# Head of a hybrid decoder block: input rows loaded first and transposed chunk by chunk, first weight unit in pieces

**Profile.** The page is one execution under the profiler, slowest core; times in us unless marked ns, Lnnn a source line. Parts: engine busy times, 40 slices in busy tenths (PEclk is TensorE's granted clock), DMA queues, the critical chain, the costliest instruction groups (busy, mean ns, idle before and its releaser), DMA issues.

```text
span 1416.6 us, 19760 instructions
## 1 busy us (share of the span) xinstructions
PE 1389.3 (98%) x6583; PEld 1154.8 (82%) x6583; DVE 1246.5 (88%) x959; ACT 1055.2 (74%) x779; POOL 402.8 (28%) x233
## 2 busy tenths in 40 slices
PE   7999999999999999999999999999999999999996
PEld 6877888878888888888888888888888888888884
DVE  5534647499999999999999999999999999999996
ACT  5234334488888888888888888888888888888875
POOL 0000001067433333333333333333333333333332
PEclk9999999999999999999999999999999999999998
DMA  8311423389999999999999999999999999999993
GB/s 312 106 38 60 134 75 123 124 305 367 385 388 383 382 380 383 379 380 374 380 378 384 375 382 381 380 378 383 382 379 382 383 387 381 383 383 381 383 358 131
DMA packets 80135, 453.73 MB, mean 320 GB/s; under 512 B 12825, under 2 KB 13089, under 8 KB 31852
## 3 DMA queue, kind: packets, MB, share of 16 engines
q1 hardware_dynamic: 68968, 432.55, 77.5%
q0 software_dynamic: 10016, 17.44, 4.8%
q10 hardware_dynamic: 1124, 3.38, 0.7%
HBM read 447.60 MB, written 22.59 MB: 332 GB/s over the span
## 4 chain that ended last, share of the span: by engine, by line
PE 93%; DVE 4%; ACT 2%; DMA 1%; issue 1%; DVEq 0%; ACTq 0%
PE ps L1947 16%; PE ps L1952 16%; PE ps L1948 16%; PE ps L1905 8%; PE ps L1907 8%; PE ps L1913 8%; PE ps L1583 4%; PE ps L1584 4%; PE ps L1591 4%; PE ps L1896 2%; PE ps L1883 2%; DVE wlo L1103 1%; PE ps L1686 1%; DVE wlo L1112 1%; PE ps L1717 1%; PE ps L1667 1%
## 5 line engine op out<-in xcount | busy, mean ns | idle before, releaser
L1947 PE MATMUL ps<-whi,xT_hi 128*128 128x512 f32 x992 | 389.4, 393 | 1.7 <-ACT ps L959 1.0
L1948 PE MATMUL ps<-whi,xT_lo 128*128 128x512 f32 x992 | 386.1, 389 | 0.0
L1112 DVE TENSOR_TENSOR wlo<-raw,whi 128x2048 fp32r<-128x2048 f32 x138 | 315.9, 2293 | 45.6 <-ACT whi L752 45.3
L752 ACT ACTIVATE whi<-raw 128x2048 fp32r<-128x2048 f32 x138 | 264.9, 1920 | 90.2 <-PE ps L1952 71.3
L1108 DVE SCALAR_TENSOR_TENSOR wlo<-raw,gffn,whi 128x2048 fp32r<-128x2048 f32 x124 | 311.0, 2551 | 0.9
L1952 PE MATMUL ps<-wlo,xT_hi 128*128 128x512 f32 x992 | 265.6, 389 | 0.0
L750 ACT ACTIVATE whi<-raw,gffn 128x2048 fp32r<-128x2048 f32 x124 | 245.5, 2004 | 9.9 <-PE ps L1952 9.9
L1947 PEld LDWEIGHTS ps<-whi,xT_hi 128*128 128x128 f32 x992 | 186.4, 188 | 40.6 <-ACT ps L959 1.4
L1952 PEld LDWEIGHTS ps<-wlo,xT_hi 128*128 128x128 f32 x992 | 186.2, 188 | 38.6
L1948 PEld LDWEIGHTS ps<-whi,xT_lo 128*128 128x128 f32 x992 | 186.4, 188 | 37.7
L1905 PE MATMUL ps<-whi,actT_hi 128*128 128x512 f32 x496 | 195.9, 395 | 0.0
(11 more groups left out here) (269 smaller groups left out, 1926.2 us busy)
## 6 DMA issues: line engine op xcount, KB each, us to landing
raw<-in_w_gate_up SPq DMA_DIRECT2D x130, 1024.0 KB, 8.6
raw<-in_w_down SPq DMA_DIRECT2D x126, 1024.0 KB, 9.1
raw_a<-in_w_gate_up SPq DMA_DIRECT2D x63, 1024.0 KB, 7.5
raw_b<-in_w_gate_up SPq DMA_DIRECT2D x63, 1024.0 KB, 8.0
raw<-in_w_in SPq DMA_DIRECT2D x14, 1024.0 KB, 5.2
raw<-in_w_out SPq DMA_DIRECT2D x4, 1024.0 KB, 5.0
x<-in_x SPq DMA_DIRECT2D x4, 512.0 KB, 7.4
acc_rows<-x SPq DMA_DIRECT2D x4, 512.0 KB, 5.3
```

Source lines behind the costliest of these rows:

```text
L752: nc.scalar.activation(whi_slot(n), raw_slot(slot_of(n)), ACT.Copy).then_inc(hi_done, 1)
L1112: nc.vector.tensor_tensor(wlo_slot(n), raw_slot(slot_of(n)), whi_slot(n).bitcast(F32), ALU.subtract).then_inc(lo_done, 1)
L1947: mm(ps[:, part, :], xT_hi[:, u, :], w_hi_ap, start=False, stop=False, skip_group_check=True)
L1948: mm(ps[:, part, :], xT_lo[:, u, :], w_hi_ap, start=False, stop=False, skip_group_check=True)
```

**Timings so far.**

| what | value |
|---|---|
| times of three runs | 1418.82, 1418.93, 1420.3 us (median 1418.93) |
| span of the profiled execution | 1416.6 us |
| TensorE matmul busy | 1389.3 us, 98% of the span |
| VectorE, ScalarE busy | 1246.5 us (88%), 1055.2 us (74%) |
| the chain that ended last | TensorE 93%, VectorE 4%, ScalarE 2%, DMA 1% |

**Reference program.**

```python
def rms_norm(x, g):
    y = xf * lax.rsqrt(jnp.mean(xf * xf, axis=-1, keepdims=True) + NORM_EPS)
    return (y * g).astype(x.dtype)

def hybrid_mixer(h, w_in, w_out, pos):
    proj = h @ w_in                     # 512 x 1024 by 1024 x 3584
    rq, rk, rv, rg, aq, ak, av = jnp.split(proj, offsets, axis=-1)
    aq = rotary(aq, pos) * DH ** -0.5   # the first group that the kernel projects
    ...
x = x + hybrid_mixer(rms_norm(x, norm_mix_g[l]), w_in[l], w_out[l], pos)
x = x + moe_ffn(rms_norm(x, norm_ffn_g[l]), ...)    # top 4 of 32 experts
return rms_norm(x, norm_final_g)
```

**Patch.**

- The DMA order on the SyncE queue becomes: rows of chunk 0, unit 0 in two halves with a semaphore each, then the chunks 1 to 3, then unit 1 and on. Before, it was unit 0, the four chunks, unit 1 and on.
- GpSimd builds the identity matrix (a memset and an affine_select), and the 64 KB DMA that brought it is gone.
- Unit 0 is split in four pieces of 128 x 512, each with semaphores, and step 0 waits piece by piece.
- The first four of the eight 128-column blocks of the input are transposed, scaled and split chunk by chunk (128 x 128 at a time): chunk 0 ahead of step 0, chunk c+1 in the middle of step c. The other four blocks are transposed at the start of step 3 and split as 128 x 512.
- ScalarE's order: input of chunk 0, unit 0, chunk 1, the DMA issues, chunk 2, unit 1 (`hi(1)`), chunk 3, the four late blocks, the squares. VectorE's order: chunk 0, unit 0, chunks 1 and 2, `lo(1)`, chunk 3, the late blocks. Before, both split the whole input first, then unit 1, and the squares followed.
- Some semaphores are merged elsewhere, to make room for the new ones.

```diff
-            load(0, 0, mixer_source(0), KU)
-            for c in range(NC):
+            sp.dma_start(x1[:, 0, :], x[0, 0:P, :]).then_inc(x_in[0], 16)
+            for half, landed in ((0, first_half_in), (1, raw_full[0])):
+                sp.dma_start(raw_unit(0, KU)[:, 2 * half:2 * half + 2, :],
+                             mixer_source(0)[:, 2 * half:2 * half + 2, :]).then_inc(landed, 16)
+            for c in range(1, NC):
                 sp.dma_start(x1[:, c, :], x[0, c * P:(c + 1) * P, :]).then_inc(x_in[c], 16)
...
+            nc.gpsimd.memset(probT[:, :], 0.0).then_inc(ident_s, 1)
+            pl.wait_ge(ident_s, 1)
+            nc.gpsimd.affine_select(out=ident, in_=probT[:, 0:P], pattern=[[-1, P]], compare_op=ALU.not_equal, fill=1.0,
+                                    base=0, channel_multiplier=1).then_inc(ident_s, 1)
...
-            act_e.dma_start(cst[:, 0:P], small_d[:, 0:P]).then_inc(cst_in, 16)
-            hi(0)
...
+            def input_hi(c):
+
+                for j in range(KU):
+                    act_e.wait_ge(xT_tr, c * KU + j + 1)
+                    nc.scalar.activation(hT_hi[:, j, c * P:(c + 1) * P], ps[:, 4 + j, c * P:(c + 1) * P], ACT.Copy,
+                                         scale=gmix[:, j:j + 1]).then_inc(hThi_s, 1)
...
+            input_hi(0)
+            for k in range(KU):
+                act_e.wait_ge(first_half_in if k < 2 else raw_full[0], 16)
+                piece = slice(k * UW, (k + 1) * UW)
+                nc.scalar.activation(whi_slot(0)[:, piece], raw_slot(0)[:, piece],
+                                     ACT.Copy).then_inc(first_hi if k < KU - 1 else hi_done, 1)
+            input_hi(1)
             act_e.wait_ge(x_in[NC - 2], 16)
             act_e.dma_start(cst[:, P:C_SMALL], small_d[:, P:C_SMALL]).then_inc(cst_in, 16)
             act_e.dma_start(mix[:, :], mix_d).then_inc(mix_in, 16)
+            input_hi(2)
             act_e.dma_start(slot_table, empty_d).then_inc(table_cleared, 16)
-            act_e.wait_ge(gmix_in, GAIN_READY)
-            for j in range(KD):
-                act_e.wait_ge(xT_tr, j + 1)
-                nc.scalar.activation(hT_hi[:, j, :], ps[:, HEAD_BANK[j], :], ACT.Copy,
-                                     scale=gmix[:, j:j + 1]).then_inc(hThi_s, 1)
             hi(1)
-
+            input_hi(3)
+            for j in range(KU, KD):
+                act_e.wait_ge(xT_tr, EARLY + j - KU + 1)
+                nc.scalar.activation(hT_hi[:, j, :], ps[:, j, :], ACT.Copy, scale=gmix[:, j:j + 1]).then_inc(hThi_s, 1)
             for c in range(NC):
-                act_e.wait_ge(x_in[c], 16)
-                nc.scalar.activation(squares0[:, c, :], x1[:, c, :], ACT.Square,
-                                     accum_out=small[:, 0, c:c + 1]).then_inc(sq, 1)
+                input_square(c)
...
+            input_lo(0)
+            for k in range(KU):
+                v.wait_ge(*((first_hi, k + 1) if k < KU - 1 else (hi_done, 1)))
+                piece = slice(k * UW, (k + 1) * UW)
+                nc.vector.tensor_tensor(wlo_slot(0)[:, piece], raw_slot(0)[:, piece], whi_slot(0)[:, piece].bitcast(F32),
+                                        ALU.subtract).then_inc(first_lo if k < KU - 1 else lo_done, 1)
+            input_lo(1)
+            input_lo(2)
+            lo(1)
+            input_lo(3)
+            for j in range(KU, KD):
+                v.wait_ge(hThi_s, EARLY + j - KU + 1)
...
+            def early_input(c):
+
                 pe.wait_ge(x_in[c], 16)
-                for j in range(KD - 1):
-                    transpose_input(j, c)
+                for j in range(KU):
+                    nc.tensor.transpose(ps[:, 4 + j, c * P:(c + 1) * P], x1[:, c, j * P:(j + 1) * P],
+                                        ident).then_inc(xT_tr, 1)
+
+            def late_input(j):
+
+                for c in range(NC):
+                    last = nc.tensor.transpose(ps[:, j, c * P:(c + 1) * P], x1[:, c, j * P:(j + 1) * P], ident)
+                last.then_inc(xT_tr, 1)
+
+            early_input(0)
...
                 elif b < NC:
-                    pe.wait_ge(hTlo_s, KU + b)
-                elif b == NC:
-                    pe.wait_ge(hTlo_s, KD)
+                    pe.wait_ge(hTlo_s, b * KU + KU)
+                if b == NC - 1:
+                    for j in range(KU, KD):
+                        late_input(j)
...
-                                  between=last_input if b == 0 else (lambda: transpose_cat(H - 1)) if b == 8 * NG - 1 else None)
+                                  ready=((lambda k: pe.wait_ge(hTlo_s, k + 1)) if b == 0 else
+                                         (lambda k: pe.wait_ge(hTlo_s, EARLY + k + 1)) if b == NC else None),
+                                  between=(lambda: early_input(b + 1)) if b < NC - 1 else (lambda: transpose_cat(H - 1)) if b == 8 * NG - 1 else None,
+                                  by_piece=b == 0)
```

More of the change, by code:

```diff
@@ L323, in build @@
     hi_done, lo_done = sem("hi_done"), sem("lo_done")
+    first_half_in, first_hi, first_lo = sem("first_unit_half_in"), sem("first_unit_hi"), sem("first_unit_lo")
+    ident_s = sem("identity_built")
     used = sem("units_used")
@@ L327, in build @@
     GAIN_IN, GAIN_TURNED, GAIN_READY = 16, 17, 18
-    slots_in, pairs_tok, ones_s = sem("slots_in"), sem("pair_tokens"), sem("ones_ready")
+    slots_in, rows_s, ones_s = sem("slots_in"), sem("entry_then_pair_rows"), sem("ones_ready")
     has_s, pair_tr, idx_first_s = sem("slots_of_expert"), sem("first_rows_product"), sem("first_rows_index")
-    table_cleared, entry_tok, entry_s, entry_out, tab_in = (sem("table_cleared"), sem("entry_tokens"), sem("entries_ready"),
+    table_cleared, entry_s, entry_out, tab_in = (sem("table_cleared"), sem("entries_ready"),
                                                             sem("entries_stored"), sem("table_in"))
@@ L375, in build @@
                                           sem("last_rows_summed"))
-    f_sum, f_sq, f_var, f_root, f_out, stored = (sem("final_sum"), sem("final_squares"), sem("final_variance"),
-                                         sem("final_root"), sem("final_rows"), sem("outputs_stored"))
+    f_sum, f_out, stored = sem("final_sum"), sem("final_rows"), sem("outputs_stored")
+    SQ_FINAL, VAR_FINAL, ROOT_FINAL = 3 * NC, NC + 1, NC + 1
     v_full = [sem(f"over_raw_full{r}") for r in range(RAW)]
@@ L398, in mixer_source @@
         return wout_v[:, g, KU * (1 - part):KU * (1 - part) + KU, :]
-    HEAD_BANK = [4, 5, 6, 7, 1, 2, 3, 4]
+    EARLY = NC * KU
     def raw_slot(r):
@@ L583, in _ @@
             nc.gpsimd.partition_broadcast(br[:, :], br_row[0:1, :]).then_inc(br_s, 1)
-            pl.wait_ge(cst_in, 32)
+            pl.wait_ge(cst_in, 16)
             nc.gpsimd.tensor_copy(tri_r[:, :], cst[:, C_TRI:C_TRI + P]).then_inc(ones_s, 1)
@@ L590, in _ @@
             nc.gpsimd.tensor_copy(entry[:, :, 0].bitcast(U32).rearrange("p (c k) -> p c k", c=NC),
-                                  cst[:, C_ROW:C_ROW + NC].unsqueeze(2).to_broadcast([P, NC, TOPK])).then_inc(entry_tok, 1)
+                                  cst[:, C_ROW:C_ROW + NC].unsqueeze(2).to_broadcast([P, NC, TOPK])).then_inc(rows_s, 1)
             nc.gpsimd.tensor_copy(tab[:, E, 0:1].bitcast(U32), cst[:, C_OFF:C_OFF + 1])
             nc.gpsimd.tensor_copy(pairs[:, :, :, 0], cst[:, C_TOK:C_TOK + NC].unsqueeze(2).to_broadcast([P, NC, E])
-                                  ).then_inc(pairs_tok, 1)
-            pl.wait_ge(pairs_tok, 1)
+                                  ).then_inc(rows_s, 1)
+            pl.wait_ge(rows_s, 2)
             pl.wait_ge(logit_s, NC)
@@ L771, in _, with input_square @@
             act_e.dma_start(gain_rows[0:KD, :], norm_mix_g[0].rearrange("(k p) -> k p", p=P)).then_inc(gmix_in, 16)
-            act_e.dma_start(cst[:, 0:P], small_d[:, 0:P]).then_inc(cst_in, 16)
-            hi(0)
             act_e.wait_ge(gmix_in, GAIN_TURNED)
             nc.scalar.activation(gmix[:, :], ps[:, 0, 0:KD], ACT.Copy).then_inc(gmix_in, 1)
-            act_e.wait_ge(cst_in, 16)
+            act_e.wait_ge(gmix_in, GAIN_READY)
+            def input_hi(c):
[3 more added lines that the diff above has]
+                                         scale=gmix[:, j:j + 1]).then_inc(hThi_s, 1)
+            def input_square(c):
+                act_e.wait_ge(x_in[c], 16)
+                nc.scalar.activation(squares0[:, c, :], x1[:, c, :], ACT.Square,
+                                     accum_out=small[:, 0, c:c + 1]).then_inc(sq, 1)
+            input_hi(0)
[5 more added lines that the diff above has]
+            input_hi(1)
             act_e.wait_ge(x_in[NC - 2], 16)
@@ L798, in cat_hi @@
                 nc.scalar.activation(cat_part(q)[0], ps[:, 4 + q % H, :], ACT.Copy).then_inc(c_hi, 1)
-            act_e.wait_ge(cst_in, 32)
+            act_e.wait_ge(cst_in, 16)
             copied = {AV: avt, RG: rgt, RV: rvt}
@@ L1068, in final_square @@
```

(66 more changed lines are left out.)

**Estimate beforehand.** The prediction took TensorE to bound the kernel almost throughout, so a head delay reaches the end. The first rotation slips from 34.80 to 37.9 us: 1418.9 + 3.1 = 1422.0 us, range 1419.8 to 1424.5.

**Outcome.** Run time went up by 0.56%.

The changed kernel took 1426.43 us (median of runs from 1424.96 to 1430.4) against 1419.01 us: the ratio is 1.0056, 95% interval 1.0041 to 1.0072. Measured again beside the experiments it was 1425.26 against 1419.15 us, ratio 1.0045 (1.0031 to 1.0059). The profiled execution took 1424.96 us, with a span of 1423.1 us against 1416.6. The forecast had the direction and the place; the loss is more than twice the 3.1 us that it summed.

What follows compares the result with a forecast made beforehand.

Steps and rivals of the forecast that it cites:

- the direction: Whole kernel: slower by over 0.2%, chance 0.53; within 0.2% had 0.37, faster by over 0.2% had 0.1.
- the place: TensorE's wait for VectorE's first rotation: the rotation and its transposes were to move from 34.80 to 37.9 us.
- TensorE's wait: Ahead of the first rotation's transposes: the early products are spent waiting twice, and 3.1 us are lost.
- the early products buy nothing: Head: products start some 7 us earlier, at about 7 us, but are spent waiting twice.
- the chain from the squares to the transposes keeps its length: Norm, angles, two unit splits and rotation, from the first square at 20.01 us: 14.8 us, left as it is.
- when the squares start: On ScalarE, behind unit 1's split and the late blocks: at 23.1 us, against 20.01 before.
- The landing: Unit 1's transfer: put at 15.0 us; in the strongest way to end not slower, 13.4, ahead of `mix`.
- Chunk 3's low parts: Behind unit 1's split, ahead of the late transposes: about 1.0 us, ending at 20.2.
- the late high parts: Ahead of the squares: the first late block's transposes take about 0.5 us, then four high parts 2.4.
- Steps 0 to 2: TensorE's steps ahead of the late transposes: should be done by about 17 us.
- the clock behind the wait: Behind TensorE's wait for the first rotation: the sum had no term for it, only the 3.1 us of delay.

**Why the direction was right and the size was not.**

The prediction failed in two terms of its sum. It let ScalarE split the second weight unit (unit 1) as soon as it landed, which put the start of the squares at 23.1 us and the loss at 3.1 us; they started at 24.45, and the rotation slipped by 4.44 us. And it priced TensorE's wait at its length alone, with nothing for the half clock behind it, which cost another 1.3 to 2.7 us.

The main cause of the loss is the norm chain: ScalarE's squares of the input rows moved behind more work and start at 24.45 us instead of 20.01, so that VectorE's first rotation, which needs the norm, ends 4.44 us later and TensorE waits 4.91 us for it. With the squares alone moved into ScalarE's idle times, and the whole change otherwise in place, the wait was 0.74 us and the kernel took 1420.16 us against 1418.59 (ratio 1.0012), where the change took 1.0045 to 1.0056 times the old time. With the old head and only the squares done twice, the kernel took 1423.8 us against 1419.15 (1.0035).

- **Right: the early products buy nothing.** The prediction said that the wait for the first rotation, between the steps 6 and 7 of the first projection, is what counts, and that whatever goes ahead of the squares moves it. The first product starts 7.96 us earlier, but by step 4 only 0.50 us of that lead is left, and the rotation takes it all.
- **Right: the chain from the squares to the transposes keeps its length.** From the first square to the transposes that wait for the rotation it was 34.80 - 20.01 = 14.79 us, and is 39.24 - 24.45 = 14.79 us.
- **Wrong in size: when the squares start.** The prediction had 23.1 us, from unit 1 landing at 15.0 and being split at once; the measured start was 24.45, 1.35 us later. The landing was right: issued at 3.64 us, unit 1 took 11.1 us and was there at 14.7. But its split began only at 16.11 us, with no idle time in front of it: ScalarE had chunk 2's high parts to do first, so the order of the engine and not the transfer held it. Chunk 2 in turn was late for the most part because step 0 ran at half clock: its products came 0.43 us apart (9.51 to 9.94 us) against 0.23 later. With idle transposes on TensorE ahead of step 0 they came 0.23 to 0.30 us apart, the split began at 15.21 and the squares at 23.55 us. Chunk 3's low parts took 1.12 us where 1.0 was put, and the late high parts began 0.69 us behind the late transposes where 0.5 was put. Steps 0 to 2 were to end by about 17 us; the last products of step 2 began at 18.99.
- **Missing: the clock behind the wait.** The prediction priced the wait alone. At the end of the 4.91 us in which TensorE stood idle its granted clock fell to 0.5, that is from 2.4 to 1.2 GHz, and step 7 began in it. That cost 1.3 us in one profiled execution: at ScalarE's second copy `qT<-ps`, just behind step 7, the kernel was 5.73 us behind the old one, of which 4.44 are the rotation. In another it was 7.22 us behind there, of which 4.48 are the rotation: 2.7 us for the same wait. With idle products in the wait the clock stayed at 1.00, and the kernel was 4.72 us behind there, of which 4.71 are the rotation.
- The Trainium skill's page "TensorE: Matmul & The Clock Gate", section "HAM oscillation — how this bites in real kernels", says that a wait between bursts of matmuls lets the clock fall back and makes the next burst start cold. This case's traces agree: 0.50 granted in the stretch from 40 to 42 us behind a wait of 4.91 us, and 1.00 in all stretches there where the wait was 0.74 us or filled.
- **Adding up.** Rotation 4.44 and clock 1.3 make 5.7 us, and the profiled span grew by 6.5. Shifts of about 0.3 us near 293 us and 0.5 us at the end make up the rest in that trace. The medians differ by 7.4 us in one measurement and 6.1 in another; the changed kernel's executions are spread over 5.4 us in the first, of which the varying time at half clock is a likely part (1.5 us was seen between two traces). The rest of the program adds its own scatter: the trace of the old head with the squares done twice is 5.5 us behind at 250 us, 3.8 us at 400 us and 5.2 us at its end, though its work there is the same, and the trace of the kernel before has a stretch of lowered clock of its own (0.83 from 270 to 280 us). So a microsecond won or lost in the head is better read at that copy than from the whole time; what sets those later shifts stays open.

Why could the change not win, even with its squares put right? The wait had no slack before: step 6's last products and VectorE's rotation ended together, at 34.84 and 34.74 us.

```profile
33.77 1.07 PE L1591 MATMUL ps<-wlo,hT_hi 128*128 128x512 f32 x4
34.05 0.69 DVE L1172 TENSOR_TENSOR rot<-rot,rtmp 128x512 f32<-128x512 f32 x1
```

With the squares moved into ScalarE's idle times the rotation still ends at 35.24 us, because VectorE works off the late low parts, what hangs on the root, the angles and two unit splits ahead of it. As long as that chain is no shorter, an earlier first product only lengthens the wait.

**What to carry to other kernels.**

Starting the busiest engine earlier is worth what its next fixed wait allows: find the first place where it waits for another engine's chain, and ask what the change puts ahead of the start of that chain, in the order in which each engine runs its instructions. Small work that only feeds a later gate, like the squares here, belongs into the idle times of the engine that the new order opens. Price an idle stretch of TensorE at its length and the slow steps behind it: here 4.4 us of delay became 5.7 to 7.2 us.

**What the runs showed of the hardware.**

- In four traces TensorE waited 4.25 to 4.91 us ahead of the first rotation, and in each the granted clock fell to 0.50, during the wait or just behind it (with the wait of 4.25 us the mean is 0.72 from 38 to 40 us and 0.50 after: a fall at about 38.9, with the transposes running since 38.68). From the transposes to the second copy the delay then grew by 1.3, 1.6, 2.2 and 2.7 us; 1.3 and 2.7 are two executions of one program with the same wait. The Trainium skill's page "TensorE: Matmul & The Clock Gate", section "What's actually happening", says of the start of a kernel that the number of slow products differs between runs of one kernel; behind this wait the traces show the same, 5.73 and 7.22 us behind for one program.
- The column of the granted clock shows 1.00 in the first 10 us, while the products there come 0.43 us apart (9.51 to 9.94 us), half the later rate: before the first change that the trace records, it was the spacing of the products that told the clock.
- Four activations of 128x128 out of PSUM took 1.14 us, four of 128x512 2.42 us: a quarter of the columns for nearly half the time. So cutting the first half of the input by chunks costs ScalarE more for the same data, an estimate of 4 x 1.14 = 4.6 us against 2.4.
